# The mixer's inner roots are spread by TensorE into a bank, row buffers are shared, and VectorE adds the squares of a pair

### What does this kernel compute?

```python
def rms_norm(x, gain):
    y = x * lax.rsqrt(jnp.mean(x * x, axis=-1, keepdims=True) + 1e-5)
    return y * gain
...
h = x + 0.5 * swiglu(rms_norm(h, g_ffn1), w_ffn1_in, w_ffn1_out)
u = rms_norm(h, g_mix)
proj = u @ w_mix_in                       # q, k, v, gate_b, gate_c, xc
attn = sliding_window_attention(q, k, v, sinks)       # rotary q and k, width 512
conv = short_gated_conv(xc, gate_b, gate_c, conv_w)   # width 512
mixed = concatenate([rms_norm(attn, g_attn_out), rms_norm(conv, g_conv_out)], axis=-1)
h = h + mixed @ w_mix_out
h = h + memory_cross_attention(rms_norm(h, g_xattn), rms_norm(mem, g_mem), w_xq, w_xkv, w_xo)
h = h + 0.5 * swiglu(rms_norm(h, g_ffn2), w_ffn2_in, w_ffn2_out)
return rms_norm(h, g_final)
```

### Which lines change?

- The roots of the inner norms are cut into two bf16 halves on GpSimd (`halves`) and spread by eight TensorE matmuls of 128 columns into a PSUM bank (`bcM`). `mscale` reads that bank. The store to HBM, the load back and their semaphores are gone. The first scale of each part now stands one slot behind the spread.
- `rsF` and `rsM` (two rows each, one for each stream and place) become one ring of two rows `rs`. The three short norms (`XH`, `NH`, `MEM`) read the bank directly.
- For the norms of four pairs, all but the very first, VectorE adds the two squared chunks of a pair in bf16 (`pre`, one slot ahead of `ss`), and TensorE sums one chunk with 4 matmuls of 1 column in place of two chunks with 8.
- The spread for the second half of a feed-forward norm moves from slot `u0 - 14` to `u0 + 5`, and that of the final norm to just before or after its first use.

```diff
+def paired(nk):
+    return nk[0] not in ("XH", "NH", "MEM") and nk[:2] != ("X", 0)
...
             put(sq[q], "sq", nk, q)
+            if paired(nk):
+                put(ss[q] - 1, "pre", nk, q)
             put(ss[q], "ss", nk, q)
...
-                put(sq[3] + 3, "bc", ck)
+                put(k - 1 if j == 7 else k + 1, "bc", ck)
...
-                    put(u0 - 14, "bc", ck)
+                    put(u0 + 5 if s else u0 - 14, "bc", ck)
...
-    put(43, "newtonM", H, 1)
-    put(44, "bst", ("M", H, 1))
-    put(46, "bld", ("M", H, 1))
-    put(49, "newtonM", H, 0)
-    put(50, "bst", ("M", H, 0))
-    put(52, "bld", ("M", H, 0))
-    for part in range(2):
+    for part, root, bc in ((1, 43, 46), (0, 49, 52)):
+        put(root, "newtonM", H, part)
+        put(bc, "bcM", H, part)
         for i in range(2):
-            put((55 if part == 0 else 49) + i, "mscale", H, part, i)
+            put(bc + 1 + i, "mscale", H, part, i)
...
-    rsF = sb("rsF", [128, 2, 512], F32)
-    rsM = sb("rsM", [128, 2, 512], F32)
+    rs = [sb(f"rs{i}", [128, 512], F32) for i in range(2)]
...
-    r_rs = {"F0": Ring(1), "F1": Ring(1), "M0": Ring(1), "M1": Ring(1)}
-    r_row, r_bst = {}, Ring(4)
-
-    def rs_place(ck):
-        n = 128 * blocks(ck)
-        if ck[0] in ("FN", "FIN"):
-            return f"F{ck[2]}", rsF[:, ck[2], 0:n]
-        k = ck[2] if ck[0] == "M" else 0 if ck[0] == "N1" else 1
-        return f"M{k}", rsM[:, k, 0:n]
+    r_rs = Ring(2)
...
+    def root_row(ck):
+        return ps[:, B.of(("bc", ck)), 0:128 * blocks(ck)] if direct(ck) else rs[r_rs.of(ck)][:, :]
...
-            for s in seen.need(("sq", nk, q), ("ones",)):
-                e.wait_ge(*s)
-            n = t.shape[1]
+            for s in seen.need(("pre", nk, q) if paired(nk) else ("sq", nk, q), ("ones",)):
+                e.wait_ge(*s)
+            n = 1 if paired(nk) else t.shape[1]
             for blk in range(blocks(nk)):
                 for i in range(n):
                     m = e.matmul(ps[:, b, blk:blk + 1], lhsT=t[:, i, blk * 128:(blk + 1) * 128], rhs=ones[:, 0:1],
...
+        def spread_M(H, part):
+
+            key = ("bcM", H, part)
+            b = open_bank(key, 4 - part)
+            t = mxb[2 * (H % 2) + part]
+            for s in seen.need(("halves", ("M", H, part)), ("consts",)):
+                e.wait_ge(*s)
+            for blk in range(4):
+                for i in range(2):
+                    m = e.matmul(ps[:, b, blk * 128:(blk + 1) * 128], lhsT=t[:, i, blk:blk + 1].to_broadcast([128, 128]), rhs=identb,
+                                 start=i == 0, stop=i == 1)
+            m.then_inc(*pe_full.tick(("bank", key), ("mxfree", H, part)))
...
-            name, dst = rs_place(ck)
-            r_rs[name].take(ck)
-            prev = r_rs[name].prev(ck)
+            prev = r_rs.prev(ck)
             for s in seen.need(("bank", key), ("rsread", prev) if prev is not None else None):
                 e.wait_ge(*s)
-            e.copy(out=dst, in_=ps[:, B.of(key), 0:128 * blocks(ck)]).then_inc(*act_out.tick(("free", key), ("rs", ck)))
+            e.copy(out=rs[r_rs.of(ck)][:, :], in_=ps[:, B.of(key), :]).then_inc(*act_out.tick(("free", key), ("rs", ck)))
...
+        def presum(nk, q):
+            t = sq_dst(nk, q)
+            for s in seen.need(("sq", nk, q)):
+                e.wait_ge(*s)
+            e.tensor_tensor(out=t[:, 0, :], in0=t[:, 0, :], in1=t[:, 1, :], op=ALU.add).then_inc(*dve_norm.tick(("pre", nk, q)))
...
-            rs = rsM[:, part, :].rearrange("p (o n) -> p o n", o=1).to_broadcast([128, 2, 512])
+            key = ("bcM", H, part)
+            row = ps[:, B.of(key), :].rearrange("p (o n) -> p o n", o=1).to_broadcast([128, 2, 512])
             t = mixT[:, 4 * part + 2 * i:4 * part + 2 * i + 2, :]
             after = [("yw", H, 2 * i), ("yw", H, 2 * i + 1)] if part else [("aw", H, blk) for blk in range(4)]
-            for s in seen.need(("rs", ("M", H, part)), *after):
-                e.wait_ge(*s)
-            e.tensor_tensor(out=t, in0=t, in1=rs, op=ALU.mult).then_inc(*dve_out.tick(("mw", H, part, i), ("rsread", ("M", H, part))))
+            for s in seen.need(("bank", key), *after):
+                e.wait_ge(*s)
+            e.tensor_tensor(out=t, in0=t, in1=row, op=ALU.mult).then_inc(
+                *dve_out.tick(("mw", H, part, i), *([("free", key)] if i else [])))
...
+        def halves(key, f, t, n):
+            for s in seen.need(("root", key)):
+                e.wait_ge(*s)
+            e.tensor_copy(out=t[:, 0, 0:n], in_=f[:, 2, 0:n]).then_inc(*pool_norm.tick(("upper", key)))
+            for s in seen.need(("upper", key)):
+                e.wait_ge(*s)
+            e.tensor_tensor(out=t[:, 1, 0:n], in0=f[:, 2, 0:n], in1=t[:, 0, 0:n], op=ALU.subtract).then_inc(
+                *pool_norm.tick(("halves", key)))
...
+                    if nk[0] != "N2":
+                        halves(nk, sm[t], smb[t], n)
...
+                    halves(("M", H, part), mx[2 * (H % 2) + part], mxb[2 * (H % 2) + part], 4)
...
-        def store_root(nk):
-            i = r_bst.take(nk)
-            t = mx[2 * (nk[1] % 2) + nk[2]] if nk[0] == "M" else sm[r_sm.of(nk)]
-            for s in seen.need(("root", nk)):
-                e.wait_ge(*s)
-            row = row_of(nk)
-            e.dma_start(out=rs_d.ap()[row:row + 1, :].rearrange("o (b p) -> p (o b)", p=128), in_=t[:, 2, :],
-                        allow_slow_non_contiguous=True).then_inc(
-                *s_bst[i].tick(("bst", nk), ("smfree", nk)))
...
-            for s in seen.need(("bst", nk), ("rsread", prev) if prev is not None else None):
-                e.wait_ge(*s)
-            row = row_of(nk)
-            sem = (s_rsF if name[0] == "F" else s_rsM)[int(name[1])]
-            e.dma_start(out=dst, in_=rs_d.ap()[row:row + 1, :].to_broadcast([128, 512])).then_inc(*sem.tick(("rs", ck)))
```

More of the change, by code:

```diff
@@ L422, in build_program @@
     h2_d = nc.dram_tensor("h2", [4 * 128, KC * 1024], F32, kind="Internal")
-    rs_d = nc.dram_tensor("roots", [48, 512], F32, kind="Internal")
     sin_d = nc.dram_tensor("sintab", [128, RT], F32, kind="Internal")
@@ L499, in build_program @@
     mx = [sb(f"mx{i}", [128, 3, 4], F32) for i in range(4)]
+    mxb = [sb(f"mxb{i}", [128, 2, 4], BF16) for i in range(4)]
     soft = [sb(f"soft{i}", [128, 6, 4], F32) for i in range(4)]
@@ L542, in build_program @@
     s_h2 = [sig(f"h2_stored{i}", 16) for i in range(4)]
-    s_bst = [sig(f"root_stored{i}", 16) for i in range(4)]
-    s_rsF = [sig(f"rsF_landed{i}", 16) for i in range(2)]
-    s_rsM = [sig(f"rsM_landed{i}", 16) for i in range(2)]
     s_cs = sig("cos_sin_landed", 16)
@@ L564, in build_program @@
     dve_out = sig("dve_bank_evicted")
-    every = [*s_const, *s_tF, *s_tM, *s_xst, *s_hF, *s_hst, *s_hM, *s_h2, *s_bst, *s_rsF, *s_rsM, s_cs, s_csh, s_pos, *s_tab, *s_prod,
+    every = [*s_const, *s_tF, *s_tM, *s_xst, *s_hF, *s_hst, *s_hM, *s_h2, s_cs, s_csh, s_pos, *s_tab, *s_prod,
              pe_full, act_gate, act_norm, act_out, act_prob, act_tab, dve_const, dve_ffn, dve_norm, dve_rope,
@@ L587, in build_program, with direct @@
     r_soft, r_pf, r_pb, r_pT = Ring(4), Ring(2), Ring(3), Ring(2)
-    r_rs = {"F0": Ring(1), "F1": Ring(1), "M0": Ring(1), "M1": Ring(1)}
-    r_row, r_bst = {}, Ring(4)
-    def rs_place(ck):
-        n = 128 * blocks(ck)
-        if ck[0] in ("FN", "FIN"):
-            return f"F{ck[2]}", rsF[:, ck[2], 0:n]
-        k = ck[2] if ck[0] == "M" else 0 if ck[0] == "N1" else 1
-        return f"M{k}", rsM[:, k, 0:n]
+    r_rs = Ring(2)
+    def direct(ck):
+        return ck[0] in ("XH", "NH", "MEM")
     for kinds in steps:
         for kind, *a in kinds:
[L600 to L604, removed]
+            if kind == "bc" and not direct(a[0]):
+                r_rs.take(a[0])
+    def root_row(ck):
+        return ps[:, B.of(("bc", ck)), 0:128 * blocks(ck)] if direct(ck) else rs[r_rs.of(ck)][:, :]
     def psb(b):
@@ L977, in pe_program @@
                     spread(*a)
+                elif kind == "bcM":
+                    spread_M(*a)
                 elif kind == "kx":
@@ L1146, in act_program @@
                     square(*a)
-                elif kind == "bc":
+                elif kind == "bc" and not direct(*a):
                     spread_out(*a)
@@ L1282, in scale @@
             dst, over = xn_dst(ck, q)
-            name, rs = rs_place(ck)
-            n = src.shape[1]
-            for s in seen.need(*ready, *over, ("rs", ck), ("gcol",)):
+            row, n = root_row(ck), src.shape[1]
+            for s in seen.need(*ready, *over, ("bank", ("bc", ck)) if direct(ck) else ("rs", ck), ("gcol",)):
                 e.wait_ge(*s)
@@ L1288, in scale @@
                 g = gain_of(ck) + n * q + i
-                m = e.scalar_tensor_tensor(out=dst[:, i, :], in0=src[:, i, :], scalar=gcol[:, g:g + 1], in1=rs, op0=ALU.mult, op1=ALU.mult)
```

(36 more changed lines are left out.)

### What does the profiler show before the change?

One profiled execution on the slowest core, in us unless ns is written; L12 is line 12 of the kernel. 1 busy time (PEld: TensorE's weight loads), 2 busy tenths in 40 slices (PEclk: granted clock), 3 DMA queues, 4 the chain that ended last, 5 costly groups with the idle time before them and its releaser, 6 DMA issues.

```text
span 3072.3 us, 45931 instructions; the slowest of 8 cores (3000.6 to 3072.3 us)
## 1 busy us (share of the span) xinstructions
PE 2671.1 (87%) x15180; PEld 1315.3 (43%) x15466; DVE 1541.7 (50%) x3250; ACT 800.3 (26%) x1787; POOL 345.0 (11%) x667
## 2 busy tenths in 40 slices
PE   5999898898779968995999879887997899689997
PEld 2554443444345434542444335333543454344443
DVE  3643564356434744563447435653475556445433
ACT  2232132223222312232323213221232232122111
POOL 1110101111001101111011001010110111001000
PEclk9999999999889988998999989998998999889998
DMA  7878777587867687878479557786577596644652
GB/s 150 142 148 150 164 173 106 107 154 156 106 148 164 103 100 159 184 149 95 94 179 213 75 95 155 147 132 143 134 133 99 125 220 124 70 104 106 159 93 76
DMA packets 170229, 409.44 MB, mean 133 GB/s; under 512 B 22544, under 2 KB 28304, under 8 KB 170000
## 3 DMA queue, kind: packets, MB, share of 16 engines
q0 software_dynamic: 68288, 235.14, 48.2%
q1 hardware_dynamic: 101712, 171.34, 20.6%
HBM read 552.25 MB, written 55.74 MB: 198 GB/s over the span
## 4 chain that ended last, share of the span: by engine, by line
PE 70%; DMA 20%; DVE 4%; issue 3%; POOL 1%; SPq 1%; ACT 0%; another core or an unknown queue 0%; DVEq 0%; POOLq 0%; ACTq 0%
PE ps L699 33%; PE ps L691 29%; DMA roots<-mx 9%; PE ps L943 4%; DMA rsM<-roots 2%; DMA xst<-x 2%; DMA xst<-h 2%; DMA wt<-w_mo 2%; DVE uF L1289 1%; DMA hF<-x 1%; DVE hF L1301 1%; PE ps L754 1%; PE ps L881 1%; DMA vo<-stage 1%; DMA wt<-w_q 1%
## 5 line engine op out<-in xcount | busy, mean ns | idle before, releaser
L699 PE MATMUL ps<-uF,wt 128*128 128x512 bf16 x5476 | 1293.1, 385 | 107.8 <-DVE sg L1234 86.2
L699 PEld LDWEIGHTS ps<-uF,wt 128*128 128x128 bf16 x5632 | 545.8, 99 | 750.2 <-issue 154.5
L691 PE MATMUL ps<-act,wt 128*128 128x512 bf16 x2741 | 635.7, 384 | 58.5 <-DVE hF L1260 54.5
L1040 ACT ACTIVATE sg<-ps 128x512 f32<-128x512 f32 (+1 forms) x374 | 215.9, 578 | 1176.5 <-PE ps L699 1060.5
L691 PEld LDWEIGHTS ps<-act,wt 128*128 128x128 bf16 x2816 | 272.3, 99 | 376.8 <-issue 74.8
L1234 DVE SCALAR_TENSOR_TENSOR sg<-sg,ps 128x512 f32<-128x512 f32 (+1 forms) x374 | 246.9, 660 | 234.6 <-ACT sg L1040 233.0
L1244 DVE TENSOR_TENSOR act<-sg,ps 128x512 bf16<-128x512 f32 x352 | 242.1, 688 | 145.6 <-PE ps L699 123.5
L1260 DVE SCALAR_TENSOR_TENSOR hF<-ps,hF 128x512 f32<-128x512 f32 x256 | 176.1, 689 | 264.9 <-PE ps L691 240.3
L691 PE MATMUL ps<-uM,wt 128*128 128x512 bf16 x990 | 241.1, 384 | 19.3 <-DVE mx L1578 10.7
L943 PE MATMUL ps<-mixT,wt 128*128 128x512 bf16 x504 | 141.6, 423 | 114.9 <-DVE mixT L1311 66.4
L1651 POOL DMA_DIRECT2D wt<-w_ffn_in x176 | 96.3, 552 | 688.2 <-PE ps L691 278.4
(11 more groups left out here) (175 smaller groups left out, 2116.2 us busy)
## 6 DMA issues: line engine op xcount, KB each, us to landing
wt<-w_ffn_in POOLq DMA_DIRECT2D x176, 512.0 KB, 10.4
wt<-w_ffn_out POOLq DMA_DIRECT2D x64, 512.0 KB, 7.8
xst<-h SPq DMA_DIRECT2D x56, 512.0 KB, 12.2
xst<-x SPq DMA_DIRECT2D x48, 512.0 KB, 8.5
hF<-x SPq DMA_DIRECT2D x32, 512.0 KB, 16.0
h<-hF SPq DMA_DIRECT2D x16, 1024.0 KB, 16.0
wt<-w_cx POOLq DMA_DIRECT2D x32, 512.0 KB, 9.5
wt<-w_mo POOLq DMA_DIRECT2D x32, 512.0 KB, 8.1
```

The source lines that it names most:

```text
L691: m = e.matmul(out, lhsT=a, rhs=b, start=i == 0, stop=i == len(pairs) - 1)
L699: m = e.matmul(out, lhsT=a, rhs=b, start=i == 0, stop=i == len(pairs) - 1)
L1040: e.activation(out=t[:, 0:n], in_=ps[:, B.of(unit), 0:n], func=AF.Tanh, scale=0.5).then_inc(*act_gate.tick(("sg", unit)))
```

### How fast was the old version?

| what | before |
|---|---|
| time, median of 3 runs | 3060.32 us |
| the profiled execution: time, and the span of its slowest core | 3073.88 us, 3072.3 us |
| TensorE busy / VectorE / ScalarE / GpSimd | 2671.1 / 1541.7 / 800.3 / 345.0 us |
| mean granted TensorE clock, this core | 0.944 of full |
| chain that ended last: TensorE, DMA | 70%, 20% |
| of it the store of the mixer's roots, and their load | 9%, 2% |
| VectorE idle before `mscale`, for the load of the root row | 221.2 us, 15 times |
| TensorE waits for `w_mo` tiles / for a square in a sum / for GpSimd's halves in a spread | 47.2 us (8 times) / 30.5 (7) / 28.0 (11) |
| the eight weight loads of one sum (`ss`), together | 0.47 us |
| VectorE's 128x512 bf16 products on bf16, two in a row | 0.75 us |

### Faster or slower?

New time over old: 0.8997, so faster.

The changed kernel took 2762.02 us (median of 4), the kernel before 3075.62 us on the same chip: ratio 0.8997, 95% interval 0.8904 to 0.909. The forecast was 2,790 us. In some executions of either kernel one die shows a lower granted clock and the time is longer; the two medians here still hold them, every ratio and range in this document leaves them out.

The account below looks back on a forecast made before the run. The prediction took TensorE to bound the span (2,671 of 3,072 us busy); from 3,060 it took 190, 95, 20 and 30 us and added 8, 30 and 25, making about 2,790 us, between 2,700 and 2,890.

Parts of the forecast that it names:

- VectorE's wait: Mixer scale and evictions behind the root's HBM round trip: removing it saves 190 of TensorE's 207 us of waits.
- SyncE's stand: SyncE no longer waits for a store's landing, so loads of h and x leave sooner: 20 us saved.
- The clock: Granted clock falls behind TensorE's stops, mean 0.944, about 172 us lost over the span: 95 us regained.
- Waits for tiles of `w_mo`: TensorE's waits for weights, 47.2 us, were to stay, which limited the gain booked for the clock.
- The additions on VectorE: 152 sums each lose four weight loads and matmuls, 30 us saved; squares added late for TensorE, 25 us lost.
- Roots cut into halves on GpSimd: GpSimd's halves come late by about 2 us, as in 11 present spreads (28.0 us): 30 us lost.
- the spreads: 16 new spreads of roots on TensorE, about 0.5 us each: 8 us lost.
- the forecast's other terms: Round-trip waits 190 us and timely loads 20 us saved; GpSimd's late halves 30 us and late squares 25 us lost.
- the saved matmuls: Four weight loads and matmuls of about 0.05 us fewer in each of 152 sums: 30 us saved.

### Why the forecast of the time held, and some of its terms did not

**The main cause.** The round trip of the mixer's inner roots through HBM cost the time, and taking it out brought the gain: with this part of the change alone the kernel took 2,809 to 2,813 us (0.9115 of before), with all of it 2,762 us (0.8997). The forecast was 2,790 us, within 2,700 to 2,890. But the trip cost more through its store than through VectorE's wait for it: with a round trip that nobody reads put back into the changed kernel, 0.9734 of before, a store in 16-byte instead of 4-byte pieces alone brought 0.9246, about 150 us. It lands sooner, so that SyncE's stand behind it shrank too, from 291.9 to 51.7 us.

**VectorE's wait, put at 190 of 207 us: the step that failed.** Before the change VectorE stands 221.2 us ahead of its scaling of the mixer's output, and three waits of TensorE, 207 us, went away with the change. The forecast took 190 us of them as the price of VectorE's wait. With the trip put back beside the new spreads and read by nobody, the kernel still took 2,975 to 3,020 us, 0.9734 of before (0.9595 to 0.9872). So VectorE's own wait is worth about 2.7% or 80 us (40 to 125 by the interval), as far as the additions and the spreads themselves cost nothing. The other 6.2%, between 0.9734 and the 0.9115 of the kernel that has only the spreads, some 190 us, are the trip's transfers and SyncE's waits. With the unread trip TensorE stops for other things instead: 93.4 us for squares that are late for an `h` or x load, and 84.4 us for weight tiles. That these stops come in the place of the former ones is my reading of the totals.

**What the transfers do.** A root store is 2 KB, but goes out in about 528 packets: the changed kernel has 13,840 packets under 512 bytes, and 22,288 with nothing put back but the 16 stores. The Trainium skill (DMA: Bandwidth & Descriptors, Rules for kernel authors) says that a non-contiguous last dimension lowers to one descriptor per element; the count agrees. With the unread trip's store in 16-byte pieces the kernel took 2,851 to 2,860 us in place of 2,975 to 3,020. Weight tiles that GpSimd issues are late too. Over the 8 cores of the kernel with the unread trip in 4-byte packets, the 236 tiles issued while a root store was under way, with over 2 us to go, took 19.2 us to land in the median, all others 8.6 us; with the 16-byte store it is 9.3 us (44 tiles) against 8.1. The Trainium skill (DMA: Bandwidth & Descriptors, Issuing engines are not separate DMA queues) says that transfers started by SyncE and by GpSimd run on the same 16 DMA engines; the late tiles, which GpSimd issues and not SyncE, agree. Why such a store holds up its neighbours is not shown: in a stretch of 10 us with a store under way the DMA engines were busy only 0.14 of the time.

**SyncE's stand, put at 20 us with the late loads.** The stand behind the landings isn't large by itself: with nothing put back but the 16 stores the changed kernel took 2,822 to 2,843 us, and with SyncE standing for them as well 2,840 to 2,864. With room for three weight tiles instead of four it may be more: moving the load of the root row 22 slots later, which cut the stand from 291.9 to 109.9 us, took the kernel with the unread trip from 0.9734 to 0.9497 of before, and the intervals touch. SyncE also waits ahead of each store, until GpSimd has the root (402.6 us before, 445.5 us with the stores put back, nothing in the changed kernel), and this delays the loads behind it. It isn't the larger part: with 16-byte pieces this wait was 466.5 us, and with a stand of 51.7 us, 16 stores and 16 loads the kernel took only 20 to 45 us more than the changed kernel with three tiles (2,814 and 2,830 us, on another chip). How the 70 us that the 16 stores cost by themselves divide between the packets and this wait is open.

**The clock, put at 95 us: about half of it.** The mean granted clock rose from 0.944 to 0.987, from 172 to 36 us of full clock missing, 136 us. But where TensorE idles a low clock costs nothing. What it cost is in TensorE's busy time: 2,690.6 us before, on the core at 0.944 with every matmul recorded, and 2,638.6 after, 52 us less, while the work stayed nearly the same (480 short matmuls fewer). The direction was read rightly: with only the stores put back the clock is 1.00 in the windows up to 520 us, in which TensorE works, and 0.50 from 525 to 545 us, where it stands.

**Waits for tiles of `w_mo`, the output projection's weights, said to stay (47.2 us): wrong.** They are gone, by a part of the diff that the forecast passed over. Four row buffers became two, and the 4 KB a partition went to the ring of mixer weight tiles, whose size is what SBUF has left: four `w_mo` tiles fit instead of three. With three, the fourth is loaded only when TensorE has done the first four of its eight units of the output projection. The changed kernel with 4 KB taken from that ring took 2,814 and 2,830 us and had 38.5 us of these waits: about 50 us of the 313 (no run of the changed kernel itself is on that chip).

**The additions on VectorE, put at 30 us gained and 25 lost: no gain.** Without them the kernel took 2,757 to 2,761 us, with them 2,778 to 2,786 on the same chip and 2,758 to 2,763 on the first. Four short matmuls less in each of 152 sums save little of TensorE's time (8.3 us of busy time), and TensorE waits 26.9 us for an addition in 14 cases.

**Roots cut into halves on GpSimd, put at 30 us lost: not there.** TensorE never waits for the mixer's halves, and waits 11.3 us for those of the other norms, against 28.0 before.

**The sum.** Shared out by runs, the 313 us are about 190 for the transfers and SyncE's waits, 80 for VectorE's wait, 50 for the ring and nothing for the additions. These add to 320 and each is uncertain by some 30 to 40 us, since the parts act on one another: with room for four tiles the stores by themselves cost 70 us. By the trace, TensorE's busy time fell by 52 us, where the forecast's terms for the clock, the additions and the spreads add to 117, and its idle time by about 258 (378 on that core before, 121 after), where the forecast's other terms add to 155. The forecast had left out the ring and the form of the store, gave too much to VectorE's wait, to the clock and to the saved matmuls, and booked losses of 30 and 25 us that are small or absent. That the sum still came within 28 us of 2,762 is in part luck: these errors partly cancelled.

### What carries over to other kernels?

A wait on a DMA names the engine that stood, not all that the DMA costs. Before a whole wait is booked as gain, look at the form of the transfer, the packets under 512 bytes and the landing times of its neighbours in the queues; 16 stores of 2 KB in 4-byte packets, with SyncE's waits ahead of them, cost this kernel some 70 us with nobody waiting for them to land. To separate the two, keep the transfer and let nobody read it. And when a buffer is added or dropped, look at what else is sized by the SBUF left over, in the change and in one's own experiments.

### What did the runs show that was not expected?

A 2 KB store in 4-byte packets takes 10.7 to 37.8 us to land (on the slowest core of the two runs that have only stores), and weight tiles issued meanwhile by another engine take about twice their time. In one place the two load issues behind such a store took 8.15 and 9.42 us of SyncE's time instead of 0.5; behind most of the stores they did not. VectorE's scale by a PSUM row takes 1.21 us, by the same row in SBUF 1.22 us.
